# DMA transposes for keys, mixers' results and part of the FFN's norms; forget gate on ScalarE; another order of rounds 20 to 24

### What does this kernel compute?

```python
h = rmsnorm(x, norm_pre_mix) * (1.0 + sc1) + sh1
zq, zf, zi, zg, zu, zv = split(h @ w_in)
# recurrence, in chunks of 64 tokens
f = lb + (1.0 - lb) * sigmoid(zf);  k = 1.0 - f
b = cumsum(log f);  qd = q * exp(b);  kd = k * exp(-b);  k_end = k * exp(b_last - b)
o = tril(qd @ kd.T) @ v + qd @ S;   S = exp(b_last) * S + k_end.T @ v
oa = rmsnorm(o, gnorm_w) * silu(zg)
# spatial gating, in chunks of 128 tokens
ob = gelu(zu) * (tril(w_s) @ layernorm(gelu(zv)) + b_s)
x = x + g1 * rmsnorm(concat([oa, ob]) @ w_out, norm_post_mix)
h2 = rmsnorm(x, norm_pre_ffn) * (1.0 + sc2) + sh2
x = x + g2 * rmsnorm((silu(h2 @ w_gate) * (h2 @ w_up)) @ w_down, norm_post_ffn)
```

### Which lines change?

Keys (`kt`) and mixers' results (`tr`) are transposed by DMAs on SP's queue from SBUF to SBUF; the factor that ScalarE applied on the way out of PSUM (gnorm) is multiplied into half of `wO` once. For groups B, C and D (tiles 5 to 16) the normed, scaled and shifted rows are made token by token in bf16, in pairs of tiles, with the modulation rows spread over all partitions once (`bc`, PE and ScalarE), and are then transposed by DMA into `hT`; groups 0 to 3 and A keep the transposes on PE. The forget gate's two affine steps go from POOL to ScalarE. Loads of groups 2, 3 and A go to ScalarE's queue. In rounds 21 to 24 the output projection comes first, the units of the FFN come behind the sequences, and the first eight units take four weight blocks with group A and then with group B.

```diff
-UNITS = [(0, j, 0) for j in range(3)] + [(0, j, 1) for j in range(3)] + [(0, j, p) for j in range(3, NJ) for p in range(2)]
+UNITS = [(0, j, 0) for j in range(4)] + [(0, j, 1) for j in range(4)] + [(0, j, p) for j in range(4, NJ) for p in range(2)]
-UP_FIRST = {22: 10, 23: 16, 24: 20}
-UP_LAST = {19: 3, 20: 8, 22: 14, 23: 18, 24: 22}
-D_AT = {5: (0, 1), 6: (2, 3, 4), 7: (5, 6, 7)}
+UP_FIRST = {20: 8, 23: 16, 24: 20}
+UP_LAST = {19: 5, 22: 14, 23: 18, 24: 22}
+PAIR_AT = {0: ("C", 1), 2: ("D", 0), 4: ("D", 1)}
+BY_DMA = [(p, q) for p in ("B", "C", "D") for q in range(2)]
...
 # PE's order
-            out += [("sc", m), ("kt", m), ("spt", m)]
+            out += [("sc", m), ("spt", m)]
-        if m is not None:
-            out.append(("tr", m))
+        if R >= 21:
+            out.append(("wo", x))
-        if n < 4:
-            out += [("trc", "C", 2 * n), ("trc", "C", 2 * n + 1)]
-        out += [("trc", "D", c) for c in D_AT.get(n, ())]
...
 # ScalarE
             def forget(g, h):
...
                 e.activation(out=tb[:], in_=bank(b_of("f", g, h)), func=AF.Tanh, scale=0.5).then_inc(*e_th.at((g, h)))
+                for hh, c0, w in heads_of(g, h):
+                    i_ = e.activation(out=fb[:, c0:c0 + w], in_=tb[:, c0:c0 + w], func=AF.Identity, scale=AB[:, 4 + hh:5 + hh], bias=AB[:, hh:hh + 1])
...
+            def key_factor(g, h):
...
+                    i_ = e.activation(out=kb_of(g, h)[:, c0:c0 + w], in_=tb[:, c0:c0 + w], func=AF.Identity, scale=AB[:, 8 + hh:9 + hh], bias=AB[:, 4 + hh:5 + hh])
-            def keys_out(i):
-            def mixed_out(i):
+            def spread(n):
+                e.wait_ge(*e_bc.by(n))
+                e.activation(out=xa[:, 2 + n, :], in_=pp[3][:, :], func=AF.Copy).then_inc(*e_bcc.at(n))
...
 # VectorE
+                if p in BY_DMA:
+                    for t in range(2):
+                        e.scalar_tensor_tensor(out=xa[:, t, :], in0=xa[:, t, :], scalar=rp[:, 1, 2 * p[1] + t:2 * p[1] + t + 1], in1=xa[:, 2, :], op0=ALU.mult, op1=ALU.mult).then_inc(*e_xs.at((p, t)))
+            def shift(p):
+                for t in range(2):
+                    e.tensor_tensor(out=normed[t], in0=xa[:, t, :], in1=xa[:, 3, :], op=ALU.add).then_inc(*e_hv.at((p, t)))
...
 # SyncE's queue
+            def pair_transposed(p):
...
+                    e.dma_start(out=hT[:, HBUF[p[0]], :, c0:c0 + 128], in_=normed[t], transpose=True).then_inc(*l_h[t].at(p))
+            def keys_transposed(i):
+                e.wait_ge(*e_kf.by(i))
+                if i > 1:
+                    e.wait_ge(*e_ds.by(i - 1))
+                e.dma_start(out=ktok_of(i).rearrange("p (h k) -> p h k", h=4), in_=kf_of(i), transpose=True).then_inc(*l_kt.at(i))
+            def mixed_transposed(i):
+                e.wait_ge(*e_on.by(i))
+                e.wait_ge(*e_ob.by(i))
+                if i != 1:
+                    e.wait_ge(*e_wo.by(before(i)))
+                e.dma_start(out=oabT[:], in_=oab[:], transpose=True).then_inc(*l_oT.at(i))
...
+                if m is not None:
+                    mixed_transposed(m)
+                if R < 23:
+                    keys_transposed(R - 6)
```

More of the change, by code:

```diff
@@ L116, in pe_order @@
         if m is not None:
-            out += [("sc", m), ("kt", m), ("spt", m)]
+            out += [("sc", m), ("spt", m)]
         if R == 9:
             out.append(("gr", 0))
+        if s in NORM_OF_SLOT:
+            trc = [("trc", NORM_OF_SLOT[s], c) for c in CBLOCKS.get(r, ())]
+        else:
+            trc = []
         seqs = [("seq", j) for j in SEQ_AT.get(R, [])]
-        out += units[0:1]
+        if R >= 21:
+            out.append(("wo", x))
         if R == 21:
-            out.append(("kt", 0))
+            out += units[0:1]
         out += seqs[0:1]
@@ L130, in pe_order @@
             out += [("gb", 0), ("q",) + gh]
-        if s < 5:
-            out += [("trc", NORM_OF_SLOT[s], c) for c in CBLOCKS.get(r, ())]
-        if x is not None and R < 24:
+        if R == 20:
+            out.append(("bc", 1))
+        out += trc
+        if x is not None and R < 21:
             out.append(("wo", x))
         if R == 21:
[L136 to L140, removed]
+            for u, q in zip(units[1:], seqs[1:]):
+                out += [u, q]
+        elif R > 21:
+            out += units[0:1]
+            for u, q in zip(units[1:], seqs[1:]):
+                out += [q, u]
         if v is not None:
@@ L249, in build_nc @@
         s0slot = [Gbc[:, 1, 0:512], Gbc[:, 1, 512:1024], gv[:], tg[:]]
-        s0bf = [lnb[:].bitcast(BF16)[:, k * 512:(k + 1) * 512] for k in range(2)]
+        s0bf = [hSb[:, k * 512:(k + 1) * 512] for k in range(2)]
         oabT_f = flat(oabT)
+        normed = [xa[:, t, :].bitcast(BF16)[:, 0:D] for t in range(2)]
         ktm = [lng[:].bitcast(BF16)[:, k * 512:(k + 1) * 512] for k in range(2)]
@@ L319, in build_nc @@
         slot_of = {b: n % NRING for n, b in enumerate(BLOCKS)}
-        l_xa = [Ev("ld_xa%d" % t, GROUP_NORMS, 16) for t in range(4)]
+        l_xa = [Ev("ld_xa%d" % t, ["0", "1"] + (BY_DMA if t < 2 else []), 16) for t in range(4)]
+        l_xb = [Ev("ld_xb%d" % t, ["2", "3", "A"], 16) for t in range(4)]
         l_xS = Ev("ld_xS", ["S1"], 16)
@@ L329, in build_nc @@
         s_v = Ev("st_v", [16, 0], 16)
-        NRM = ["0", "1", "2", "3", "S1", "A", "B", "C", "S2", "D"]
-        SQ = [(p, t) for p in NRM for t in (range(1) if p in ("S1", "S2") else range(4))]
+        NRM = ["0", "1", "2", "3", "S1", "A", ("B", 0), ("B", 1), ("C", 0), "S2", ("C", 1), ("D", 0), ("D", 1)]
+        SQ = [(p, t) for p in NRM for t in (range(1) if p in ("S1", "S2") else range(2) if p in BY_DMA else range(4))]
+        e_bc = Ev("pe_bcast", range(2)); e_bcc = Ev("act_bcast", range(2))
+        e_hb = Ev("pool_hb", [(p, t) for p in BY_DMA[:-4] for t in range(2)]); e_hv = Ev("dve_hb", [(p, t) for p in BY_DMA[-4:] for t in range(2)])
+        l_h = [Ev("ld_h%d" % t, BY_DMA, 16) for t in range(2)]
         e_sq = Ev("act_sq", SQ); e_pp = Ev("pool_prstd", NRM); e_xs = Ev("dve_xs", SQ)
@@ L508, in scores @@
                 i_.then_inc(*e_sc.at(i))
[L510 to L515, removed]
             def spatial(i):
@@ L565, in sequence @@
                 i_.then_inc(*e_sds.at(j))
[L567 to L573, removed]
             def project_out(i):
                 take("wo", i)
-                e.wait_ge(*e_oT.by(i))
+                e.wait_ge(*l_oT.by(i))
                 if i == 1:
-                    e.wait_ge(*l_wo.by(0))
+                    e.wait_ge(*e_suD.by("gw"))
                 for half in range(2):
@@ L596, in gate_rows_spread @@
                 i_.then_inc(*e_gb.at(n))
+            def spread(n):
+                take("bc", n)
+                e.wait_ge(*md_done(4 - n))
+                for c in range(8):
+                    i_ = e.matmul(pp[3][:, c * 128:(c + 1) * 128], lhsT=bc(Gs[:, 2 + n, c, 0:1], [[0, 128]]), rhs=ident[:], start=True, stop=True)
+                i_.then_inc(*e_bc.at(n))
             def gate_up(u):
@@ L602, in gate_up @@
                 if j == 0:
-                    e.wait_ge(*(e_hS.by(("S2", 1)) if part == 2 else e_h.by(((("A", "B"), ("C", "D"))[sg_][part], 7))))
+                    if part == 2:
+                        e.wait_ge(*e_hS.by(("S2", 1)))
+                    elif (sg_, part) == (0, 0):
+                        e.wait_ge(*e_h.by(("A", 7)))
+                    else:
+                        p = (("A", "B"), ("C", "D"))[sg_][part]
+                        e.wait_ge(*l_h[0].by((p, 1)))
+                        e.wait_ge(*l_h[1].by((p, 1)))
                 src = lambda kc: hS[:, kc, :] if part == 2 else hT[:, part, kc, :]
@@ L695, in pe_program @@
                 else:
-                    {"sc": scores, "kt": key_transposes, "spt": spatial, "ds": state_step, "o": outputs, "tr": mixed_transposes,
-                     "wo": project_out, "gr": gate_rows, "dn": down}[nm](key[1])
+                    {"sc": scores, "spt": spatial, "ds": state_step, "o": outputs,
+                     "bc": spread, "wo": project_out, "gr": gate_rows, "dn": down}[nm](key[1])
         def act_program(e):
@@ L708, in act_program, with load_group @@
             junk_before = [None]
+            def load_group(p):
+                for t in range(4):
+                    i = FIRST[p] + t
+                    if p == "A":
+                        e.wait_ge(*x1_stored(i))
+                    e.dma_start(out=xa[:, t, :], in_=x1d[i] if p == "A" else xp_t[i - 1]).then_inc(*l_xb[t].at(p))
             def oi_copy():
@@ L757, in act_program, with heads_of @@
             fg = FG.index
+            def heads_of(g, h):
+                return [(hh, hh * 128, 128) for hh in range(4)] if g == 0 else [(h, 0, 512)]
             def forget(g, h):
@@ L898, in act_program @@
                 units = UNITS_AT.get(R, [])
[L899 to L900 removed]
+                seqs = SEQ_AT.get(R, [])
                 if v is not None:
                     forget(*gh)
```

(159 more changed lines are left out.)

187 lines of the change are left out of this document (87 added, 100 removed).

### Where does the old version spend its time?

How to read it: one execution, slowest core, us unless ns; L and a number is a source line. 1 busy time by engine, 2 the same in 40 slices (tenths; PEclk the granted TensorE clock), 3 DMA queues, 4 the chain that set the end, 5 groups by cost and what they waited for, 6 DMA issues and landing times.

```text
span 975.7 us, 15912 instructions; the slowest of 8 cores (961.6 to 975.7 us)
## 1 busy us (share of the span) xinstructions
PE 856.2 (88%) x5104; PEld 437.7 (45%) x5104; DVE 395.0 (40%) x617; ACT 310.5 (32%) x647; POOL 428.5 (44%) x490
## 2 busy tenths in 40 slices
PE   0488877997998897798796999999999999999995
PEld 0333534554554453444342443444455555554442
DVE  1177368776867874556530321111222211121111
ACT  3123554454456454533222411123222111211010
POOL 4235566777787778524251462123222222201333
PEclk9889889999999998999998999999999999999998
DMA  9999982595251136959949999924248667701232
GB/s 177 156 153 190 163 159 47 93 215 94 65 188 52 44 130 110 162 130 176 201 69 214 117 158 138 95 87 184 104 86 81 66 66 71 73 9 44 107 109 87
DMA packets 158161, 113.89 MB, mean 117 GB/s; under 512 B 94577, under 2 KB 140785, under 8 KB 158082
## 3 DMA queue, kind: packets, MB, share of 16 engines
q0 software_dynamic: 124848, 49.82, 46.2%
q1 hardware_dynamic: 33234, 63.06, 19.9%
HBM read 139.86 MB, written 22.81 MB: 167 GB/s over the span
## 4 chain that ended last, share of the span: by engine, by line
PE 57%; DMA 14%; issue 10%; DVE 8%; POOL 7%; ACT 3%; POOLq 0%; SPq 0%; DVEq 0%; ACTq 0%
PE pp L456 37%; PE pp L624 15%; DMA wI<-w_in 4%; DMA tb<-w_gate 3%; DMA qk<-w_up 3%; DMA xa<-xp 2%; PE pp L646 2%; PE pp L487 2%; ACT junk L719 1%; POOL xr L1483 1%; DMA Gbc<-s 1%; DVE mt L1190 1%; DVE xa L1017 1%; DVE Pb L1060 1%; POOL fb L1407 1%
## 5 line engine op out<-in xcount | busy, mean ns | idle before, releaser
L456 PE MATMUL pp<-hT,qk 128*128 128x512 bf16 x880 | 203.0, 385 | 4.8 <-DMA qk<-w_up 1.9
L456 PEld LDWEIGHTS pp<-hT,qk 128*128 128x128 bf16 x880 | 85.7, 99 | 106.4 <-issue 15.2
L456 PE MATMUL pp<-wI,hT 128*128 128x512 bf16 x512 | 121.9, 394 | 11.5 <-DMA wI<-w_in 5.6
L1190 DVE SCALAR_TENSOR_TENSOR mt<-pp,rm,Gbc 128x1024 f32<-128x1024 f32 x34 | 43.5, 1280 | 155.0 <-POOL rm L1370 155.0
L719 ACT ACTIVATE junk<-pp 128x128 bf16<-128x128 f32 (+1 forms) x102 | 53.6, 525 | 161.3 <-PE pp L624 136.4
L1483 POOL TENSOR_TENSOR xr<-mt,xr 128x1024 f32<-128x1024 f32 x34 | 80.3, 2361 | 48.6 <-DVE mt L1190 48.6
L1368 POOL TENSOR_SCALAR rm<-ssm 128x1 f32<-128x1 f32 x34 | 7.7, 227 | 207.0 <-ACT junk L719 207.0
L1220 DVE TENSOR_TENSOR wI<-Pb,pp 128x512 bf16<-128x512 f32 x43 | 29.6, 688 | 142.2 <-ACT Pb L869 142.2
L1220 DVE TENSOR_TENSOR wI<-Pi,pp 128x512 bf16<-128x512 f32 x45 | 31.0, 688 | 135.0 <-ACT Pi L869 135.0
L456 PEld LDWEIGHTS pp<-wI,hT 128*128 128x128 bf16 x512 | 50.7, 101 | 75.7 <-issue 22.8
L1505 POOL DMA_DIRECT2D qk<-w_gate x33 | 29.9, 907 | 113.8 <-PE pp L456 113.7
(11 more groups left out here) (257 smaller groups left out, 1317.0 us busy)
## 6 DMA issues: line engine op xcount, KB each, us to landing
x1d<-xr SPq DMA_DIRECT2D x17, 512.0 KB, 3.3
xr<-x1d SPq DMA_DIRECT2D x17, 512.0 KB, 3.2
qk<-w_gate POOLq DMA_DIRECT2D x33, 256.0 KB, 9.3
xa<-xp SPq DMA_DIRECT2D x16, 512.0 KB, 13.0
xr<-xp SPq DMA_DIRECT2D x16, 512.0 KB, 9.6
xa<-x1d SPq DMA_DIRECT2D x16, 512.0 KB, 7.4
yp<-xr SPq DMA_DIRECT2D x16, 512.0 KB, 2.6
qk<-w_up POOLq DMA_DIRECT2D x22, 256.0 KB, 9.2
```

The lines of the kernel that those rows point to most:

```text
L456: i_ = e.matmul(out, lhsT=lhs(kc), rhs=rhs(kc), start=(kc == 0), stop=(kc == 7))
L1190: e.scalar_tensor_tensor(out=mt[:], in0=pr[:, :], scalar=rm[:, 0:1], in1=Gbc[:, smp, :], op0=ALU.mult, op1=ALU.mult).then_inc(*e_mt.at((ki ...
```

### What were the times without the change?

| | us |
|---|---|
| time, median of 3 runs | 982.6 (979.59 to 984.44) |
| profiled execution, own time | 977.38 |
| its span on the slowest core | 975.7 |
| PE busy | 856.2 (88%) |
| POOL busy | 428.5 (44%) |
| DVE busy | 395.0 (40%) |
| ACT busy | 310.5 (32%) |

### What was predicted before the run?

The prediction saw rounds 8 to 24 bound by a loop through all engines about every 20 us, and the FFN mostly by PE alone. 982.6 - 28 (busy time) - 4 (waits) + 5 (weights) = 955 us, range 934 to 982.

### What happened to the run time?

Change in run time: +0.84%.

The kernel after the change takes 990.02 us (median of 7 runs), the kernel before, run beside it, 982.6 us. The ratio of their times is 1.0084, 95% interval 1.0055 to 1.0114: slower by about 8 us, where 955 us was forecast.

A forecast was written before the change was run, and what follows sets the result against it.

The forecast's parts named there:

- counted as 4 us gained: PE's waits ahead of the transposes that leave it, 10.8 us, counted at a third because other waits will take their place.
- they have most of a round of slack: 34 transposes of tiles and 12 of norms, in one in-order queue with unknown landing time, can land most of a round later.
- Busy time alone gives 25 to 31 us less: On PE: transposes of groups B to D, mixers' results and keys go, the spread comes; 25 to 31 us less work.
- the 96 transposes that go: 96 of PE's 256 f32 transposes, 8 per block of groups B, C, D: 15.9 us by busy time, 10.4 on the chain.
- counted at 2.5: Spread of the two modulation rows, added on PE: 16 small f32 matmuls, about 2.5 us.
- the loop gets shorter too: Rounds 8 to 24: POOL loses two 0.8 us steps per round; ScalarE loses the evictions and gains those steps.
- The part that was called sure: First down projection: 7 us of the busy time saved are sure, because PE is never idle there.
- The fear that the weights would come late, 5 us: Rounds 21 to 24 and the units behind: with full DMA engines, a guessed 5 us of gain becomes a wait for weights.
- The strongest way to slower: Transposes sharing engines with weight loads land after their slack and block the queue: 2.5 us in each of 17 rounds, 1018 us.

### Why was the prediction wrong?

The change is slower by 0.84% because of two things that stand beside what it is named for, and each of them was measured by undoing it. Together they cost about 25 us (2.5%), more than the whole loss: without them what is left is 1.7% faster than before. The waits of PE that go with its transposes were counted as 4 us gained; on the slowest core PE's idle time grew by 30 us instead.

- The main cause is a PSUM bank, a cost that the prediction put at nothing. The change let the product of the state step take its bank from the ring of four that the f32 transposes of PE use; with four blocks to a round, the fourth always lands on that bank and waits for VectorE's state update, which stands behind the scan in VectorE's list: six waits per core, 10.9 to 12.2 us in all. With the old banks alone put back the kernel took 972.3 us (ratio to before 0.9936 instead of 1.0084), and the same move of one bank, made in the kernel before, cost 2.5% (1.0 to 3.9%). The prediction did not see it: it priced the operations that the diff removes and adds, and not the lines that deal out the banks.
- The second cause is the step "they have most of a round of slack", said of all transposes that go to the DMA queue. It is true of the mixers' results, for which PE waited 3.3 us in all on the slowest core, but not of the keys: they are ready at the end of a round and wanted at the start of the next, up to tile 13 within 2.8 to 6.5 us of their issue where PE did not wait. Most land in time (median 3.6 us). The first keys of the groups, issued among loads, landed after up to 22.2 us, and PE waited 12.7 to 28.5 us per core. With the keys of tiles 1 to 16 back on PE the kernel took 981.6 us (0.9981); with both undone 965.4 us (0.9833), so the two costs add up.
- "Busy time alone gives 25 to 31 us less" was mis-sized too (the 96 transposes that go are four to a block, not eight; their number is right). PE's busy time fell by 19 us: the transposes that went and the spread of the modulation rows that came (4.0 us, counted at 2.5) make 25.4 us less, but the untouched output projection went from 387 to 439 ns a matmul and took 11.8 us back, seen at a granted clock of 0.945 to 0.954 in the mean of a core instead of 0.958 to 0.968, and 0.50 just after the longest wait.
- The step "the loop gets shorter too" was right in kind and covered by the two causes. Rounds 14 to 19 took 118.2 us before and 124.5 after; with the old banks alone put back they took 110.7 us. In rounds 9 to 13, with the keys back on PE, two cores at a mean clock of 0.94 to 0.95 took 103.5 us, where the kernel before took 108.0 to 109.1 us at 0.93 to 0.96; the six other cores of that execution ran these rounds at 0.77 to 0.80 and took 111.1 to 116.2 us.
- The part that was called sure held: the first down projection, from which two groups' transposes went, together with the units behind it became 8.5 us shorter (7 forecast). The fear that the weights would come late, 5 us, did not come true: PE's waits for gate and up weights fell from 9.6 to 0.4 us on the slowest core, and the units ahead of the first down projection became 4.6 us shorter.
- The strongest way to slower was named right in kind (a transpose lands after its slack among the loads), but it was priced over 17 rounds (1018 us) and given a chance of 0.11; it struck one to four keys per core.

Not settled: rounds 20 to 24, which the change also puts in another order, lost 6.3 us, and with both causes undone they still lose 8.2 us. That would be most of the 11 us by which the kernel with both undone (0.9833 of the time before) falls short of the 955 us. PE waits there 7.7 us for the transposed norms of tiles 7 and 8, 4.1 us for the copy of the spread rows, and 14.8 us (8.9 before) for ScalarE's copies of the sample sequences' states, but the new order was not tried alone.

### What carries over to other kernels?

When a diff takes buffers or tiles out of a rotating pool, work out again who comes to share a bank with whom, and who has to drain it first: that cost more here than the late transposes. A transpose on a DMA queue belongs where its consumer is most of a round away; price it at its longest landing among the loads in flight, not at the median, and leave on PE the one that the next step needs at once. Compare a stage of two profiles only at a like granted clock: a stretch at 0.81 hid a gain of 5 us in rounds 9 to 13, and cores of one execution that ran the same program at both clocks showed it.

### What did the runs show of the hardware?

The time in which a small DMA transpose lands (128 x 512, bf16) spread from 2.4 to 22.2 us on one core with what else was in flight; the longest was the first of the kernel, and with 3 MB of loads on the two hardware queues moved behind it, it landed after 10.7 to 12.8 us on the eight cores instead of 21.3 to 24.6. The transposes of the mixers' results, 128 x 1024 in bf16 (256 KB), took a median of 3.8 us to land on the slowest core and 3.0 at best, the plain stores of 512 KB from `xr` 3.4 and 2.6 us. The Trainium skill's page "Advanced Engine Details and Errata" (section "X-Bar Transpose (TRN2)") says that transposing DMAs on TRN2 are as fast as regular ones; by these landing times, of half the bytes, they were not at this size.

PE's granted clock differed between cores that ran the same program in the same execution. After its wait of 13.9 us for keys PE ran at 0.50, its lower level of 1.2 GHz, for 4.4 us. Besides, in the kernel with the keys back on PE, cores 2 to 7 ran rounds 9 to 13 at a mean clock of 0.77 to 0.80 and cores 0 and 1 at 0.94 to 0.95; cores 0 and 1 had their slow stretch in rounds 20 to 24 instead (0.83, 154.8 to 155.2 us, against 0.92 to 0.95 and 141.9 to 146.4 us on the others). At 0.81 342 matmuls kept PE busy for 49.5 us, at 1.00 344 for 43.9 us. What made the clock fall to 0.81 is open.
